# A hybrid decoder layer: v and vs projected with tokens on the partitions, and a third place for split weights

**Profile.** One profiled execution on the slowest core, in us unless ns is written; L12 is line 12 of the kernel. 1 busy time (PEld: TensorE's weight loads), 2 busy tenths in 40 slices (PEclk: granted clock), 3 DMA queues, 4 the chain that ended last, 5 costly groups with the idle time before them and its releaser, 6 DMA issues.

```text
span 279.8 us, 6165 instructions
## 1 busy us (share of the span) xinstructions
PE 270.1 (97%) x2147; PEld 236.5 (85%) x2147; DVE 188.1 (67%) x453; ACT 168.7 (60%) x387; POOL 84.5 (30%) x100
## 2 busy tenths in 40 slices
PE   7999999999999999999998999999999999999992
PEld 2789998998997887998776999999998976767892
DVE  4695886599844545946337877777867794927773
ACT  5884569532692323188987677797786663628621
POOL 4557604310302042243042875342450510000000
PEclk9999999999999999999999999999999999999998
DMA  6989796469899969504462117104008404040043
GB/s 227 326 267 241 171 252 126 146 196 270 216 310 265 291 215 288 185 0 153 150 220 93 37 40 225 42 0 152 0 20 294 162 0 150 2 150 0 21 179 121
DMA packets 29986, 43.39 MB, mean 155 GB/s; under 512 B 3027, under 2 KB 22483, under 8 KB 29956
## 3 DMA queue, kind: packets, MB, share of 16 engines
q1 hardware_dynamic: 26226, 29.76, 36.7%
q0 software_dynamic: 3728, 13.24, 15.2%
q10 hardware_dynamic: 2, 0.00, 0.0%
HBM read 39.59 MB, written 3.41 MB: 154 GB/s over the span
## 4 chain that ended last, share of the span: by engine, by line
PE 74%; ACT 10%; DVE 5%; DMA 5%; issue 2%; SPq 1%; DVEq 0%; ACTq 0%
PE Z L1494 12%; PE Z L1499 12%; PE Z L1495 12%; PE T L1411 4%; PE O L1635 4%; DMA w_raw<-in_w_in 4%; PE S L1536 3%; PE Z L1449 2%; PE S L1449 2%; PE S L1450 2%; PE Z L1451 2%; PE S L1451 2%; PE Z L1450 2%; PE O L1571 2%; ACT w_hi L815 2%
## 5 line engine op out<-in xcount | busy, mean ns | idle before, releaser
L1494 PE MATMUL Z<-act_hi,w_hi 128*128 128x288 f32 (+1 forms) x344 | 89.7, 294 | 0.4 <-ACT zvs L892 0.3
L1495 PE MATMUL Z<-act_lo,w_hi 128*128 128x288 f32 (+1 forms) x344 | 88.2, 288 | 0.0
L1494 PEld LDWEIGHTS Z<-act_hi,w_hi 128*128 128x128 f32 x344 | 64.8, 188 | 2.6 <-issue 1.6
L1495 PEld LDWEIGHTS Z<-act_lo,w_hi 128*128 128x128 f32 x344 | 64.9, 189 | 0.0
L708 POOL TENSOR_TENSOR w_lo<-w_raw,w_hi 128x1024 fp32r<-128x1024 f32 x16 | 38.3, 2396 | 57.6 <-ACT w_hi L815 57.6
L1499 PE MATMUL Z<-act_hi,w_lo 128*128 128x256 f32 (+1 forms) x336 | 48.9, 288 | 0.0
L1499 PEld LDWEIGHTS Z<-act_hi,w_lo 128*128 128x128 f32 x336 | 44.9, 188 | 0.0
L815 ACT ACTIVATE w_hi<-w_raw 128x1024 fp32r<-128x1024 f32 x32 | 33.5, 1051 | 15.4 <-DMA w_raw<-in_w_out 10.1
L1059 DVE TENSOR_TENSOR w_lo<-w_raw,w_hi 128x1024 fp32r<-128x1024 f32 x15 | 18.1, 1211 | 16.2 <-ACT w_hi L815 16.2
L965 ACT ACTIVATE probs<-S,nmax 128x128 f32<-128x128 f32 (+3 forms) x32 | 16.6, 523 | 14.4 <-DVE nmax L1285 14.3
L1172 DVE STREAM_TRANSPOSE kT<-k_ring 128x1024 f32<-128x1024 f32 x16 | 19.8, 1236 | 0.4 <-PE S L1536 0.3
(11 more groups left out here) (274 smaller groups left out, 561.4 us busy)
## 6 DMA issues: line engine op xcount, KB each, us to landing
w_raw<-in_w_in POOLq DMA_DIRECT2D x10, 1024.0 KB, 7.2
k_ring<-in_cache_k SPq DMA_DIRECT2D x64, 128.0 KB, 4.3
v_ring<-in_cache_v SPq DMA_DIRECT2D x64, 128.0 KB, 3.4
w_raw<-in_w_out SPq DMA_DIRECT2D x8, 512.0 KB, 4.4
x_sb<-in_x_prompt SPq DMA_DIRECT2D x4, 512.0 KB, 5.5
x_res<-in_x_prompt SPq DMA_DIRECT2D x4, 512.0 KB, 5.3
out<-y_sb SPq DMA_DIRECT2D x8, 256.0 KB, 2.0
w_raw<-in_w_in SPq DMA_DIRECT2D x2, 512.0 KB, 7.5
```

The source lines that it names most:

```text
L1494: mm(out, wh[:, k, :], act_hi[:, k, cols], start=(k == 0), stop=False)
L1495: mm(out, wh[:, k, :], act_lo[:, k, cols], start=False, stop=False)
```

**Starting point.**

| | us |
|---|---|
| median of 3 runs | 280.58 (280.38 to 280.93) |
| profiled execution | 281.49 |
| its span in the trace | 279.8 |
| TensorE matmuls busy | 270.1 (97%) |
| VectorE busy | 188.1 (67%) |
| ScalarE busy | 168.7 (60%) |
| GpSimd busy | 84.5 (30%) |
| mean granted TensorE clock | 0.997 |

**Task.**

```
h = rms_norm(x, g_pre)                       # 544 tokens x 1024
z = h @ w_in                                 # 1024 x 3072, fp32
q, k, v, ga, u, vs, gg = split(z, [512, 768, 1024, 1536, 2048, 2560])
att = moba(q, k, v)                          # v: 4 heads x 64; v rows are also an output
u = gelu(u)
v_rows = group_layer_norm(gelu(vs), g_sgu)   # mean and variance over 64 channels, per token
mixed = tril(w_sp[g]) @ v_rows + b_sp        # per chunk of 128 tokens, per group g of 64 channels
gm = u * mixed
y = x + rms_norm(concat(att * silu(ga), gm * silu(gg)) @ w_out, g_post)
```

**Change tried.** The tile order becomes q0-3, v0-1, k0-1, vs0-1, u0-1, vs2-3, u2-3, then ga and gg as before. The tiles of v and vs are done as three pairs: a block of 128 tokens of `act_hi` or `act_lo` is stationary and 256 columns, those of the pair of weight tiles, move. A pair has four quarters, one for each 128 prompt tokens. The 32 sample tokens of a pair come ahead of its first quarter, in fp32: `xs`, their hi + lo, is stationary with 32 columns, the unsplit weights move 64 columns at a time, and the four groups of columns stand on four groups of 32 partitions of PSUM. The turns of v and vs go away; one turn of the sample k rows is left (KVS). ScalarE writes v and gelu(vs) straight into their row layouts, with four small instructions of 32 partitions for each pair's sample rows, and the group norm centres in place in SBUF.

Both tiles of a pair have to be split ahead of its quarters: `w_hi` and `w_lo` get a third place, and a table says at which half each tile is split. The load of weights into the place of a pair's raw weights also waits until the sample product has read them. Some steps of the sample attention stand one or two halves later in the list (KOW, DOWN, OWN, DSM, DEX, DPT). Buffers in SBUF are laid out anew.

```diff
-ORDER = ([("q", j, Q_T + j) for j in range(4)] + [("k", j, K_T + j) for j in range(2)]
-         + [("v", j, V_T + j) for j in range(2)] + [("vs", j, VS_T + j) for j in range(4)]
-         + [("u", j, U_T + j) for j in range(4)] + [("ga", j, GA_T + j) for j in range(4)]
+ORDER = ([("q", j, Q_T + j) for j in range(4)] + [("v", j, V_T + j) for j in range(2)]
+         + [("k", j, K_T + j) for j in range(2)] + [("vs", j, VS_T + j) for j in range(2)]
+         + [("u", j, U_T + j) for j in range(2)] + [("vs", j, VS_T + j) for j in range(2, 4)]
+         + [("u", j, U_T + j) for j in range(2, 4)] + [("ga", j, GA_T + j) for j in range(4)]
...
+PAIRS = [TILE_OF["v", 0], TILE_OF["vs", 0], TILE_OF["vs", 2]]
+PAIR_OF = {n + e: n for n in PAIRS for e in range(2)}
...
+NEXT_SPLIT = {5: 3, 6: 4, 7: 5, 10: 6, 12: 7, 13: 8, 14: 9, 17: 10, 20: 11, 21: 12, 22: 13, 25: 14, 28: 15, 30: 16}
+NEXT_SPLIT.update({2 * n: n + 1 for n in range(16, NT)})
+SPLIT_SLOT = {0: 1, 1: 2, 2: 0, 3: 1, 4: 0, 5: 2, 6: 1, 7: 2, 8: 0, 9: 1, 10: 2, 11: 0, 12: 1, 13: 2, 14: 0}
...
+def quarter(n, half):
+
+    return 2 * (n - PAIR_OF[n]) + half if n in PAIR_OF else None
...
-    after(12, ("KOW",))
-    after(14, ("DSC", 2), ("DSC", 3), ("DOWN",))
-    after(15, ("OWN",), ("DSM", 0))
-    after(17, ("DEX", 0))
-    after(16, ("KVN", 4), ("KVN", 0))
-    for n, h in enumerate((17, 20, 22)):
-        after(h, ("KVN", 1 + n))
+    after(14, ("DSC", 2), ("DSC", 3))
+    after(15, ("KOW",))
+    after(16, ("DOWN",), ("OWN",), ("DSM", 0))
+    after(18, ("DEX", 0), ("KVS",))
...
-    for n, h in enumerate((24, 25, 27, 28)):
-        after(h, ("VSN", n))
+    for tt, h in zip(LN_ORDER, (25, 26, 27, 28, 29)):
+        after(h, ("VSN", tt))
...
+        def w_split_pair(hi, n, k):
+
+            first, second = split_slot(n), split_slot(n + 1)
+            return (w_hi if hi else w_lo)[:, first:second + 1:second - first, k * P:(k + 1) * P]
...
+                if 2 * m - 4 in PAIRS:
+                    pool.wait_ge(raw_read, PAIRS.index(2 * m - 4) + 1)
...
-                        nc.scalar.activation(kv32[:, 2 + j, cols], bank[:, 0:wide], ACT.Copy).then_inc(z_free["act"], 1)
+                        tt = quarter(n, half)
+                        if tt == 3:
+                            act.wait_ge(stored_v[0], 16)
+                            act.wait_ge(vst_done, 1)
+                        nc.scalar.activation(vn_t[:, tt % 3, :], bank[:, 0:KVW], ACT.Copy).then_inc(v_taken, 1)
+                        ins = nc.scalar.activation(v_st[:, tt, :, 0:HD], bank[:, 0:KVW].rearrange("p (h d) -> p h d", h=KVH), ACT.Copy)
+                        if tt == 0:
+                            for c in range(4):
+                                ins = nc.scalar.activation(kv_s[:, KVW + c * GCH:KVW + (c + 1) * GCH], bank[c * SMP:(c + 1) * SMP, KVW:KVW + GCH], ACT.Copy)
+                        ins.then_inc(z_free["act"], 1)
...
-                        nc.scalar.activation(zvs[:, j, cols], bank[:, 0:wide], ACT.Gelu_apprx_tanh).then_inc(z_free["act"], 1)
+                        ins = nc.scalar.activation(vn[:, a, tt, :], bank[:, 0:KVW], ACT.Gelu_apprx_tanh)
+                        if tt == 0:
+                            for c in range(4):
+                                ins = nc.scalar.activation(vn_s[:, a * KVW + c * GCH:a * KVW + (c + 1) * GCH],
+                                                           bank[c * SMP:(c + 1) * SMP, KVW:KVW + GCH], ACT.Gelu_apprx_tanh)
+                        ins.then_inc(z_free["act"], 1)
...
+                    if t in PAIR_OF:
+
+                        first, tt = PAIR_OF[t], quarter(t, half)
+                        out, rows = z_bank(h)[:, 0:KVW], tokens(tt)
+                        if tt == 0:
+                            m = first // 2
+                            pe.wait_ge((w_in_p if w_by_pool(first) else w_in_s)[m % 2], w_load_count(first))
+                            pe.wait_ge(xs_made, 1)
+                            raw, _ = w_in_pair(m)
+                            for k in range(KD):
+                                for c in range(4):
+                                    last = mm(z_bank(h)[c * SMP:(c + 1) * SMP, KVW:KVW + GCH], xs[:, k, :], raw[:, k, c * GCH:(c + 1) * GCH],
+                                              start=(k == 0), stop=(k == KD - 1))
+                            last.then_inc(raw_read, 1)
+                            pe.wait_ge(w_hi_done, split_count(first + 1))
+                        for k in range(KD):
+                            mm(out, act_hi[:, k, rows], w_split_pair(True, first, k), start=(k == 0), stop=False)
+                            mm(out, act_lo[:, k, rows], w_split_pair(True, first, k), start=False, stop=False)
+                        if tt == 0:
+                            for n_ in (first, first + 1):
+                                pe.wait_ge(w_split[lo_by(n_)], lo_count(n_))
+                        for k in range(KD):
+                            last = mm(out, act_hi[:, k, rows], w_split_pair(False, first, k), start=False, stop=(k == KD - 1))
+                        last.then_inc(z_full, 1)
+                        continue
...
-                elif kind == "VSN":
-                    tt = s[1]
-                    bank_free(pe, n)
-                    if tt == 0:
-                        pe.wait_ge(z_free["act"], freed(Z_FREED_BY, 2 * TILE_OF["vs", 3] + 1)[1])
-                    for j in range(4):
-                        last = turn(n, j * P, zvs[:, j, tokens(tt)], P, ROWS[tt])
-                    last.then_inc(t_full, 1)
```

More of the change, by code:

```diff
@@ L79, with split_slot @@
 HALF_AT = {nh: h for h, nh in enumerate(HALF_ORDER)}
+NEXT_SPLIT = {5: 3, 6: 4, 7: 5, 10: 6, 12: 7, 13: 8, 14: 9, 17: 10, 20: 11, 21: 12, 22: 13, 25: 14, 28: 15, 30: 16}
+NEXT_SPLIT.update({2 * n: n + 1 for n in range(16, NT)})
+SPLIT_SLOT = {0: 1, 1: 2, 2: 0, 3: 1, 4: 0, 5: 2, 6: 1, 7: 2, 8: 0, 9: 1, 10: 2, 11: 0, 12: 1, 13: 2, 14: 0}
+LN_ORDER = [4, 0, 1, 2, 3]
+def split_slot(n):
+    return SPLIT_SLOT.get(n, 1 if n % 2 else 2)
+def quarter(n, half):
+    return 2 * (n - PAIR_OF[n]) + half if n in PAIR_OF else None
 def schedule():
@@ L105, in schedule @@
         after(34 + j, ("KTD", j))
-    after(19, ("DPT", 0))
-    after(20, ("DSC", 4), ("DSC", 5), ("DPV", 0, 0), ("DPV", 0, 1))
+    after(20, ("DSC", 4), ("DSC", 5), ("DPT", 0))
+    after(21, ("DPV", 0, 0), ("DPV", 0, 1))
     after(22, ("DPV", 0, 2), ("DPV", 0, 3))
@@ L164 @@
 for _s in SCHEDULE:
[L165 to L166 removed]
+    _by = {"WT": ["act", "act"], "WB": ["dve"], "KVS": ["act"],
+           "DPT": ["act", "dve"], "DOT": ["dve"], "PTR": ["dve", "dve"],
            "SP": ["dve"], "SPS": ["dve"]}.get(_s[0], [])
@@ L200, in next_split @@
 def next_split(n, half):
-    if (n, half) == (2, 1):
-        return 3
-    return n + 1 if half == 0 and n >= 3 else None
+    return NEXT_SPLIT.get(HALF_AT[n, half])
 def split_count(n):
@@ L234 @@
 LNM_N = position("LNM")
+VSN_N = position("VSN")
 def o_bank(u):
@@ L286, in build @@
         ZB = 4 * TOK * 4
-        R_Z = region(3 * ZB)
+        R_Z = region(ZB)
         zu = place("zu", [P, 4, TOK], fp32, R_Z)
[L289 to L298, removed]
+        qbd = place("qbd", [P, 2, 4, KVH, 2, 32], fp32, R_Z + ZB - 8192)
+        R_VN = region(8192 + 8192)
+        g_rows = place("g_rows", [P, D], fp32, R_VN)
+        wsp = place("wsp", [P, GRP, P], fp32, R_VN)
+        vn = place("vn", [P, 2, 4, KVW], fp32, R_VN)
+        w2_lo = place("w2_lo", [P, 2, D], f32r, R_VN)
+        w_hi = place("w_hi", [P, 3, D], f32r, R_VN + 4096)
+        R_G = region(ZB + 8192)
+        ones_sq = place("ones_sq", [P, P], fp32, R_G)
+        kv32 = place("kv32", [P, 2, TOK], fp32, R_G)
+        zgg = place("zgg", [P, 4, TOK], fp32, R_G)
+        w_lo = place("w_lo", [P, 3, D], f32r, R_G + ZB - 4096)
+        R_W = region(16384)
         w_raw = place("w_raw", [P, 2, 2 * D], fp32, R_W)
-        w_hi = place("w_hi", [P, 2, D], f32r, R_W + 16384)
-        w_lo = place("w_lo", [P, 2, D], f32r, R_W + 24576)
         R_Q = region(32768)
@@ L311, in build @@
         y_sum = place("y_sum", [SMP, 2, 512], fp32, R_Q + 26624)
-        R_V = region(4096 + 8192 + 10240)
-        vn_t = place("vn_t", [P, 2, KVW], fp32, R_V)
+        R_V = region(4096 + 8192 + 10752)
+        vn_t = place("vn_t", [P, 3, KVW], fp32, R_V)
+        xs = place("xs", [P, KD, SMP], fp32, R_V + 3072)
         ln_sq = place("ln_sq", [P, 512], fp32, R_V)
@@ L321, in build @@
         warm = place("warm", [P, 512], bf16, R_V + 4096)
-        vn = place("vn", [P, TT, 512], fp32, R_V + 12288)
+        w4_hi = place("w4_hi", [P, D], f32r, R_V + 12288)
+        zga = place("zga", [P, 4, TOK], fp32, R_V + 12288)
+        vn_s = place("vn_s", [SMP, 512], fp32, R_V + 20992)
         VW = KVW + 2
@@ L427, in build @@
         v_in = [sem(f"v_in{n}") for n in range(4)]
-        stored_v = [sem("stored_v0"), sem("stored_v1")]
+        stored_v = [sem("stored_v0"), sem("stored_v1"), sem("stored_v2")]
```

(111 more changed lines are left out.)

48 lines of the change are left out of this document (19 added, 29 removed).

**Effect.** The edit cost 3.0% of the run time.

The changed kernel takes 289.01 us (median of 4 runs, 287.60 to 290.42) against 280.54 us (280.38 to 280.93) of the kernel before in the same job: 1.030 times as long, with a 95% interval of 1.0243 to 1.0357. It is slower by 8.5 us. The profiled execution took 290.42 us, with a span of 288.7 us in the trace.

A forecast was written before the change was run, and what follows sets the result against it. TensorE was taken as the bound: 1.8 us saved on sample columns, 3.3 on turns, perhaps 0.5 on stationary changes, against 3.3 added for sample rows, sum about -2.3 us; predicted 278.3 us, range 275.8 to 280.9.

The forecast's parts named there:

- TensorE bounds the stretch: In the projection, TensorE matmuls busy 97% of the span, without gaps; work taken away should come off nearly one for one.
- 2.3 were forecast: Sum of TensorE's removed and added work over the three pairs of v and vs tiles: about -2.3 us.
- changes of the stationary matrix: Between turns and projection on TensorE: perhaps 0.5 us more saved as about 30 turns vanish.
- The sample rows: Added 32 small fp32 matmuls a pair on TensorE: estimated 1.1 us a pair, 3.3 us in all.
- ScalarE and the other engines are not full: ScalarE gets 12 small evictions and loses copies of turned tiles; with room on all other engines, that should hide.
- the strongest way to the other side: Waits at the pairs or for a bank, 3.5 to 4 us, eat the gain; kernel takes about 282 us.
- waits for the weight splits at each pair: Before a pair's first quarter ends, TensorE might wait 1 to 1.5 us for ScalarE's or GpSimd's split.
- a bank held by the later sample attention: Alternative to the split waits: later sample attention holds a bank; 3.5 to 4 us of waits stated for the case.

**Why the prediction was wrong.**

The forecast was 278.3 us, and 289.01 was measured. The main cause of the loss is the place of the group norm's serial steps in the list that all engines walk. Such a step goes from VectorE (mean, centring) to ScalarE (square) and back (variance). The kernel before lists two of the five behind halves 24 and 25, ahead of a 7 us chain of VectorE for the sample attention, and three behind that chain. The change lists them behind 25 to 29, so that the second one stands behind half 26. Its square then waits on ScalarE for the eviction of half 26, and VectorE, waiting for the square, began the chain 4.6 us after its input was there. ScalarE stood 6.63 us in the next square, whose input was queued behind the chain, and TensorE stood 2.7 us for an eviction that ScalarE could not reach, then 1.3 us for a copy by VectorE, and then worked 4 us at a granted clock of 0.63 and 0.52. From half 29 to half 31 this cost 5.8 us against the kernel before. With the norm's steps left out of both kernels, the change took 280.59 us and its control 279.55: 1.0 us apart instead of 8.5. And in the kernel before, listing the first two of the norm's steps one half later, and nothing else, gave 286.86 us, 6.3 us slower.

- The prediction said that TensorE bounds the stretch, so that work taken from it comes off nearly one for one. The work did shrink: without the norm's steps TensorE was busy 1.8 us less in the change than in its control, where 2.3 were forecast (0.5 of them, for changes of the stationary matrix, without a row behind it). But a TensorE that is busy 97% of the time bounds only as long as the others keep their distance, and here they lost it.
- The sample rows were forecast at 1.1 us a pair. From start to start they took 1.03 us in each of the three. This term was right.
- The step that failed is the sentence that ScalarE and the other engines are not full, so that their part should hide: it put the norm's moved steps at nothing. It was read from shares of the whole span, 60% and 67%. In the stretch between half 25 and the end of the second round of the sample attention VectorE and ScalarE were not free but waited for each other: five norm steps beside the 7 us chain. What showed in its place is 4.6 us by which the chain was held, 6.63 us for which ScalarE stood, and 5.8 us lost by TensorE. The diff showed the new places of the norm's steps, and the chain's place, unchanged, is in the same list; what stands behind what was not followed.
- As the strongest way to the other side the prediction named waits for the weight splits at each pair, or a bank held by the later sample attention, 3.5 to 4 us in all and 282 us. No wait for a split appeared at a pair: in the third pair the first quarter began right behind the sample product. The later sample attention did cost two waits of 1.3 us. The norm was not named, and the loss was more than twice the size.
- The repair by moving the steps in the list did not come off. With the norm behind 27 to 30 the kernel took 291.37 us: the chain was free, but the copy of the second round's turned probabilities then stood behind the norm, and TensorE waited 6.3 us, some 1.9 of them for a centring that took 2.57 us instead of 0.69 beside a weight split on GpSimd. That share comes from the new layout, which centres in SBUF. With the last three steps inside the prompt attention it took 289.84 us: no wait up to 150 us, then 3.4 us for the softmax near 160 us. Each order tried put the wait elsewhere.

What stays open: whether some order of the list has room for the norm under this tile order. Every order tried listed the steps later, none earlier. The tile order did not force the second step behind half 26: in the changed kernel it waits for half 24 of vs only, and the last one for half 27, so by the code's own waits the places of the kernel before, behind 24, 25, 27, 28 and 29, were possible. That is the obvious repair, and no run shows what it gives. The change with both vs pairs side by side was not tried either, since the places of the split weights would then lie over the buffer that receives gelu(vs). So the loss is shown to need the norm's steps, and their place alone is shown to cost 6.3 us in the kernel before; that their place is all of it in the changed kernel is argued from its trace.

**What to carry to other kernels.**

When a change reorders the producer of a small serial stage, follow that stage: which engine's list it stands in, what stands behind it there, and which eviction TensorE needs from the same engine. Busy shares of 60% say little about it; two engines that each walk their list in order and hand work back and forth can stop a third that is 97% busy. Before judging a reordering, move only that stage in the old kernel, or leave it out of both: here these two experiments said more than three attempts at a better order.

**What the runs showed of the hardware.**

Centring in place, with both inputs in SBUF, took 0.69 us on VectorE at most times and 2.61 us once in the changed kernel. GpSimd's timeline of the changed kernel shows a weight split that had started just before the 2.61 us instruction, which began at 130.72 us:

```profile
130.40 2.38 POOL L745 TENSOR_TENSOR w_lo<-w_raw,w_hi 128x1024 fp32r<-128x1024 f32 x1 [17.11 <-ACT w_hi L865]
```

It ended at 132.78, and 0.55 us later VectorE's instruction ended at 133.33: nearly the time it takes alone. This happened again with the norm behind 27 to 30, twice (2.63 and 2.57 us), and with its last steps inside the prompt attention, once (1.75 us); each time VectorE's instruction ended 0.55 to 0.56 us after the split. In the kernel before, which reads the turned tile from PSUM, the same operation averaged 0.684 us over five, and one of them ran beside a split without growing longer:

```profile
122.08 0.69 DVE L1264 SCALAR_TENSOR_TENSOR vn<-ln_mu,T 128x512 f32<-128x512 f32 x1
```

```profile
121.60 2.40 POOL L708 TENSOR_TENSOR w_lo<-w_raw,w_hi 128x1024 fp32r<-128x1024 f32 x1 [8.04 <-ACT w_hi L815]
```

The Trainium skill, "SBUF — State Buffer", section "Who interferes with whom", states that a VectorE instruction with two SBUF inputs contends with a GpSimd instruction that reads SBUF, and that the later one waits until the first is done; these rows agree. So a move from PSUM to SBUF can make an instruction open to a wait of 1.9 us. What it adds to the time depends on who waits: in the changed kernel ScalarE was busy with the sample probabilities until 134.13 us, after the 2.61 us instruction had ended, so its square was not held up; with the norm behind 27 to 30 some 1.9 us of TensorE's wait of 6.29 us are its price, read from the trace and not measured by itself.

The granted clock fell behind the long stretches of waits: to 0.52 in the changed kernel after TensorE had been busy 4.0 of 8 us, and to 0.50 in the run with three norm steps inside the prompt attention. Behind the waits of 1.3 us at 66 and 76 us in the changed kernel no slice of the page shows it below 0.9, and in the change without the norm's steps no slice at all does. The waits of 2.7 and 1.3 us in the changed kernel thus cost some 1.6 us beyond their own length.
